# Head pairs of a time-mix layer: chunk matrices as 32x32 blocks on diagonal tiles of the array

**Profiler page.** The page is one execution under the profiler, slowest core; times in us unless marked ns, Lnnn a source line. Parts: engine busy times, 40 slices in busy tenths (PEclk is TensorE's granted clock), DMA queues, the critical chain, the costliest instruction groups (busy, mean ns, idle before and its releaser), DMA issues. The chain is left out here.

```text
span 4365.8 us, 72112 instructions
## 1 busy us (share of the span) xinstructions
PE 3963.4 (91%) x29289; PEld 3759.7 (86%) x29289; DVE 3024.8 (69%) x3965; ACT 1459.2 (33%) x2056; POOL 1466.1 (34%) x778
## 2 busy tenths in 40 slices
PE   5897898899989687979999999999979999999997
PEld 4896787778777567969999999999979999999996
DVE  1565454555355533348997888888868999999996
ACT  1343322222122111142223444444324444434333
POOL 0332323322332120003355444434443444444441
PEclk8998898999899788989999999999999999999998
DMA  8221222222222124222248999999999999999994
GB/s 372 83 90 52 80 77 88 87 96 77 78 96 77 55 71 171 77 81 78 93 158 321 384 385 387 388 374 374 385 345 357 386 375 381 379 384 361 370 357 167
DMA packets 214273, 982.33 MB, mean 225 GB/s; under 512 B 21952, under 2 KB 101952, under 8 KB 106560
## 3 DMA queue, kind: packets, MB, share of 16 engines
q1 hardware_dynamic: 92256, 524.19, 31.6%
q0 software_dynamic: 57984, 409.37, 24.0%
q10 hardware_dynamic: 63840, 46.15, 3.2%
HBM read 917.54 MB, written 62.09 MB: 224 GB/s over the span
## 5 line engine op out<-in xcount | busy, mean ns | idle before, releaser
L93 PE MATMUL PS<-first_HH,tail_WH 128*128 128x352 f32 (+1 forms) x3072 | 977.5, 318 | 46.8 <-DVE first_HL L1751 31.1
L95 PE MATMUL PS<-first_HH,tail_WL 128*128 128x352 f32 (+1 forms) x3072 | 960.8, 313 | 0.0
L94 PE MATMUL PS<-first_HL,tail_WH 128*128 128x352 f32 (+1 forms) x3072 | 958.9, 312 | 0.0
L93 PE MATMUL PS<-dn_BH,tail_WH 128*128 128x352 f32 x2048 | 669.2, 327 | 39.9 <-DVE dn_BL L2331 23.7
L95 PE MATMUL PS<-dn_BH,tail_WL 128*128 128x352 f32 x2048 | 660.6, 323 | 0.0
L94 PE MATMUL PS<-dn_BL,tail_WH 128*128 128x352 f32 x2048 | 658.8, 322 | 0.0
L2307 POOL DMA_INDIRECT dn_VR<-in_v_rows,tail_EI x192 | 436.3, 2272 | 578.0 <-DVEq L2350 556.6
L93 PEld LDWEIGHTS PS<-first_HH,tail_WH 128*128 128x128 f32 x3072 | 585.2, 190 | 50.9 <-issue 31.4
L94 PEld LDWEIGHTS PS<-first_HL,tail_WH 128*128 128x128 f32 x3072 | 586.7, 191 | 0.5
L95 PEld LDWEIGHTS PS<-first_HH,tail_WL 128*128 128x128 f32 x3072 | 583.6, 190 | 0.0
L2056 POOL DMA_INDIRECT up_UR<-in_u_rows,tail_EI x192 | 412.9, 2150 | 504.0 <-DVEq L2137 485.4
(11 more groups left out here) (401 smaller groups left out, 7402.9 us busy)
## 6 DMA issues: line engine op xcount, KB each, us to landing
tail_WR<-in_peer_u SPq DMA_DIRECT2D x128, 1024.0 KB, 9.0
tail_WR<-in_peer_v SPq DMA_DIRECT2D x128, 1024.0 KB, 7.7
mix_RING<-in_w_ada SPq DMA_DIRECT2D x88, 1024.0 KB, 4.9
mix_RING<-in_w_in SPq DMA_DIRECT2D x37, 1024.0 KB, 4.8
tmp_z<-up_ZB ACTq DMA_DIRECT2D x128, 176.0 KB, 7.7
tmp_gd<-up_STG ACTq DMA_DIRECT2D x22, 1024.0 KB, 18.6
dn_GG<-tmp_gd SPq DMA_DIRECT2D x16, 1408.0 KB, 10.5
dn_ZI<-tmp_z SPq DMA_DIRECT2D x128, 176.0 KB, 6.2
```

The costliest lines, as they stand in the source:

```text
L93: nc.tensor.matmul(out, r32(wh), r32(xh), start=first, stop=False)
L94: nc.tensor.matmul(out, r32(wh), r32(xl), start=False, stop=False)
L95: return nc.tensor.matmul(out, r32(wl), r32(xh), start=False, stop=last)
```

**Timings so far.**

| what | before |
|---|---|
| time, median of 3 (lowest to highest) | 4367.6 us (4361.31 to 4368.18) |
| profiled execution, time and span | 4367.31 us, span 4365.8 us |
| PE, DVE, ACT, POOL busy, share of the span | 91%, 69%, 33%, 34% |
| one pair, issue of the POOL store of line 1253 to the next (888.53 to 1035.25 us) | 146.7 us |
| steps 0, 1 and 2 of that pair (939 to 971, to 1005.6, to 1036.5 us) | 32.0, 34.6 and 30.9 us |
| PE busy in them | 27.8, 30.1 and 26.8 us |
| granted TensorE clock in them | 0.89, 0.90 and 0.78 |
| rest of the pair, 1036.5 to 1085.4 us | 48.9 us, PE busy 47.7 us, clock 1.00 |

**Reference program.**

```python
def _wkv_step(S, inp):
    r, w, k, v, kk, kka = inp
    sa = jnp.einsum('bhij,bhj->bhi', S, -kk)
    S = S * w[:, :, None, :] + sa[..., None] * kka[:, :, None, :] + v[..., None] * k[:, :, None, :]
    y = jnp.einsum('bhij,bhj->bhi', S, r)
    return S, y
...
    S, y = lax.scan(_wkv_step, S0.astype(f32), seq)
```

**Patch.** The matrices of a chunk are stored and multiplied as 32x32 blocks (MM, TL, ZS), four blocks on the diagonal tiles of the array in turns, and the states and their updates (SB, SI, GS, K0) as 64x64 blocks on two. VectorE forms the parts of all levels in one multiplication; LT on GpSimd, and the transposition at level 0, are gone, in place of which TensorE computes the transposed product directly. The products for R2 and Y0 go to the PSUM banks of the state updates and are read with those at the end of a step. In the sample step, the last modulation product and scan products stand between the closing products.

```diff
+    TL = m.sb("TL", [P, 2, 6, 2, CH_CHUNK])
     R2 = m.sb("R2", [P, 2, P])
     Y0 = m.sb("Y0", [P, 2, P])
-    GS = m.sb("GS", [P, 8, P])
-    K0 = m.sb("K0", [P, 8, P])
-    SB = m.sb("SB", [P, 9, P])
-    SI = m.sb("SI", [P, 8, P])
+    GS = m.sb("GS", [P, 8, 64])
+    K0 = m.sb("K0", [P, 8, 64])
+    SB = m.sb("SB", [P, 9, 64])
+    SI = m.sb("SI", [P, 8, 64])
...
-            nc.tensor.matmul(PS[:, 7, CH_CHUNK * n:CH_CHUNK * n + CH_CHUNK], SB[:, n, :],
-                             R2[:, n // 4, 32 * (n % 4):32 * (n % 4) + 32], start=True, stop=True)
-            nc.tensor.matmul(PS[:, 7, 256 + P * (n % 2):256 + P * (n % 2) + P], GS[:, n, :], SB[:, n, :],
-                             start=True, stop=True).then_inc(s_done, 1)
+            for h in range(2):
+                nc.tensor.matmul(PS[head[h], 7, CH_CHUNK * n:CH_CHUNK * n + CH_CHUNK], SB[head[h], n, :],
+                                 R2[head[h], n // 4, chunk[n % 4]], start=True, stop=True)
+            at = 256 + 64 * (n % 2)
+            for h in range(2):
+                mm = nc.tensor.matmul(PS[head[h], 7, at:at + 64], GS[head[h], n, :], SB[head[h], n, :],
+                                      start=True, stop=True)
+            mm.then_inc(s_done, 1)
 
...
-                for c, kind in enumerate((KB_, KK_)):
+                for c in range(4):
                     for h in range(2):
-                        rows = slice(64 * h, 64 * h + 64)
-                        mm = nc.tensor.matmul(PS[:, 2 * x + h, 256 * c:256 * c + 256], chan_view(kind, x, step)[rows],
-                                              two_kinds(rows, KA_, x, step), start=True, stop=True)
-                        if c == 1:
-                            mm.then_inc(mm_prod, 1)
+                        nc.tensor.matmul(PS[chunk[c], 2 * x + h, A_AT:A_AT + CH_CHUNK],
+                                         chan_view(KA_, x, step)[head[h], chunk[c]],
+                                         chan_view(KB_, x, step)[head[h], chunk[c]], start=True, stop=True)
+                for k, kind in enumerate((KB_, KK_)):
+                    for c in range(4):
+                        for h in range(2):
+                            mm = nc.tensor.matmul(PS[chunk[c], 2 * x + h, 64 * k:64 * k + 64],
+                                                  chan_view(kind, x, step)[head[h], chunk[c]],
+                                                  two_kinds(head[h], KA_, x, step)[:, :, chunk[c]], start=True, stop=True)
+                mm.then_inc(mm_prod, 1)
 
             for x in range(2):
...
+                    for c in range(4):
+                        mm = nc.tensor.matmul(PS[chunk[c], 4 + x, 64 * h:64 * h + 64], MM[chunk[c], 2 * x + h, 1, :],
+                                              TK[chunk[c], x, 2, 64 * h:64 * h + 64], start=True, stop=True)
                 mm.then_inc(x_done, 1)
             if step:
                 pe.wait_ge(gk_ready, u)
...
-            for lv in range(last + 1):
+            for lv in range(1, last + 1):
                 for x in range(2):
-                    pe.wait_ge(lt_ready, n0 + (2 * lv + x + 1))
-                    if lv:
-                        pe.wait_ge(t_ready, n0 + (2 * lv + x - 1))
+                    pe.wait_ge(t_ready, n0 + (2 * lv + x - 1))
                     for h in range(2):
-                        q = 2 * x + h
-                        if lv == 0:
-                            mm = nc.tensor.transpose(PS[:, 2 * x, P * h:P * h + P], LT[:, 0, q, :], IDENT[:])
-                        else:
-                            mm = nc.tensor.matmul(PS[:, 2 * x, P * h:P * h + P], LT[:, lv % 2, q, :], TB[:, 0, q, :],
+                        for c in range(4):
+                            at = Z_AT + CH_CHUNK * h
...
                     pe.wait_ge(z_ready, n1 + (2 * lv + x - 1))
                     for h in range(2):
-                        q = 2 * x + h
                         if lv < last:
-                            nc.tensor.matmul(PS[:, 2 * x + 1, P * h:P * h + P], TB[:, 1, q, :], ZS[:, q, :],
-                                             start=True, stop=True)
-                        mm = nc.tensor.matmul(PS[:, 2 * x + 1, 256 + P * h:256 + P * h + P], ZS[:, q, :], TB[:, 1, q, :],
-                                              start=True, stop=True)
+                            for c in range(4):
+                                nc.tensor.matmul(PS[chunk[c], 2 * x + 1, Z_AT + CH_CHUNK * h:Z_AT + CH_CHUNK * h + CH_CHUNK],
+                                                 TL[chunk[c], x, 1, h, :], ZS[chunk[c], 2 * x + h, :],
+                                                 start=True, stop=True)
+                        at = Z_AT + 2 * CH_CHUNK + CH_CHUNK * h
+                        for c in range(4):
+                            mm = nc.tensor.matmul(PS[chunk[c], 2 * x + 1, at:at + CH_CHUNK],
+                                                  ZS[chunk[c], 2 * x + h, :], TL[chunk[c], x, 1, h, :],
+                                                  start=True, stop=True)
                     mm.then_inc(t_done, 1)
                 if step:
...
-                    mm = nc.tensor.matmul(PS[:, 4 + x, P * h:P * h + P], TB[:, 1, 2 * x + h, :], AXX[:, 2 * x + h, :, :],
-                                          start=True, stop=True)
+                    for c in range(4):
+                        mm = nc.tensor.matmul(PS[chunk[c], 4 + x, P * h:P * h + P], TL[chunk[c], x, 1, h, :],
+                                              AXX[chunk[c], 2 * x + h, :, :], start=True, stop=True)
                 mm.then_inc(aw_done, 1)
+                if step == 2:
+                    pe_modulation(pe, i, 7, 4 * x, 4 * x + 4)
+                    pe_scan(pe, i, 1, 4 + x)
 
...
+                for c in range(4):
+                    for h in range(2):
+                        nc.tensor.matmul(PS[head[h], c, at:at + CH_CHUNK], AW[chunk[c], x, 0, h, :],
+                                         MM[chunk[c], 2 * x + h, 0, :], start=True, stop=True)
+                at += CH_CHUNK
+                for c in range(4):
+                    for h in range(2):
...
+                                              MM[chunk[c], 2 * x + h, 2, :], start=False, stop=True)
+                if step == 2:
+                    pe_modulation(pe, i, 7, 8 + 4 * x, 12 + 4 * x)
+                    pe_scan(pe, i, 1, 6 + x)
+
             for x in range(2):
-                at = 256 * x
+                at = P * x
                 for c in range(4):
...
-                                     start=True, stop=True)
+                    for h in range(2):
+                        nc.tensor.matmul(PS[head[h], c, at:at + 64], AW[chunk[c], x, 0, h, :], TK[chunk[c], x, 0, head[h]],
+                                         start=True, stop=True)
+                at += 64
                 for c in range(4):
...
+                        nc.tensor.matmul(PS[head[h], c, at:at + 64], TK[chunk[c], x, 0, head[h]], AW[chunk[c], x, 1, h, :],
+                                         start=True, stop=False)
                 for c in range(4):
-                    mm = nc.tensor.matmul(PS[:, c, at + P:at + 2 * P], TK[chunk[c], x, 1, :], TK[chunk[c], x, 2, :],
-                                          start=False, stop=True)
+                    for h in range(2):
+                        mm = nc.tensor.matmul(PS[head[h], c, at:at + 64], TK[chunk[c], x, 1, head[h]],
...
-                    for lv in range(LEVELS[step]):
-                        for x in range(2):
-                            if lv >= 2:
-                                pool.wait_ge(t_ready, per_level(i, step, 0) + (2 * lv + x - 3))
-                            G.tensor_tensor(LT[:, lv % 2, 2 * x:2 * x + 2], MM[:, 0, 2 * x:2 * x + 2, :],
-                                            bcast(LM[:, lv, :], 1, 2), ALU.mult)
-                            pool.drain().then_inc(lt_ready, 1)
...
-            for q in range(4):
-                dve.wait_ge(mm_prod, 4 * u + (q + 1))
-                V.tensor_tensor(MM[:, :, q, :], PS[:, q, :].rearrange("p (k t) -> p k t", k=4), MASK[:],
+            n0, n1 = per_level(i, step, 0), per_level(i, step, 1)
+            for x in range(2):
+                dve.wait_ge(mm_prod, 2 * u + (x + 1))
+                prod = PS[:, 2 * x:2 * x + 2, 0:P].rearrange("p h (k t) -> p h k t", k=4)
+                V.tensor_tensor(TL[:, x, 1:6], bcast(prod[:, :, 0], 1, 5), bcast(LC[:, 0:5], 2, 2), ALU.mult)
+                V.tensor_tensor(TL[:, x, 0], PS[:, 2 * x:2 * x + 2, A_AT:A_AT + CH_CHUNK],
+                                bcast(LC[:, 5], 1, 2), ALU.mult)
+                dve.drain()
+                V.tensor_tensor(TL[:, x, 0:2], TL[:, x, 0:2], bcast(bcast(MC[:, 3], 1, 2), 1, 2), ALU.add)
+                dve.drain().then_inc(t_ready, 1)
+                V.tensor_tensor(MM[:, 2 * x:2 * x + 2], prod[:, :, 1:4], bcast(MC[:, 0:3], 1, 2),
                                 ALU.mult).then_inc(mm_ready, 1)
...
```

(148 more changed lines are left out.)

60 lines of the change are left out of this document (21 added, 39 removed).

**After the run.** Change in run time: -1.7%.

The changed kernel takes 4298.0 us (median) against 4367.9 us in the same comparison: 0.9827 of the time before, 95% interval 0.9801 to 0.9853, so faster by 1.7%, clear of the noise but under 2%. Of its four executions three took 4285.6 to 4301.7 us (median 4294.3), and one, at a lower clock, took 10203.3 us; it is in the median and not in the ratio.

What follows compares the result with a forecast made beforehand. TensorE bounds the head pairs through short chains waiting for other engines; 4 us gained per prompt step and 2 in the sample step, less 3 us of transfer waits, net 7 a pair, 56 for eight: 4310 us, range 4210 to 4385.

Steps and rivals of the forecast that it cites:

- the closing products: At the end of a step, behind the inversion: forecast to grow by 2.5 us.
- the sum: Head pairs: 4 us gained per prompt step, 2 in the sample step, 3 lost to transfer waits; net 7 a pair.
- The chances: For the whole kernel: faster 0.75, same 0.07, slower 0.18.
- waiting and not arithmetic: TensorE in the head pairs: 704 small records cost about 20 us against 16 for 200 now, so only waits shrink.
- the price of a small record: TensorE's small matmuls: 29 ns each, from eight records starting within 0.23 us, so 704 take about 20 us.
- a level: One level of a step: 3.4 us to about 2.7; the first, at low clock, gains 2 more.
- the stretch from the products to the first Z: Start of a step: 6.8 us to about 5, with LT and the transposition gone and VectorE's operands smaller.
- the wait for the modulation's single buffer: Modulation products already wait 0.38 us for their transfer; shorter intervals add an estimated 3 us for a pair.
- the branch of cheap records: Small records overlap further, to 15 ns; products halve and the kernel takes about 4210 us, held by the transfers.
- The other side: Small records cost 40 ns: 7 us more per prompt step, 5 per sample step, about 4460 us; slower given 0.18.

**Why the time was right and the sum was not.**

The forecast was 4310 us, and 4298.0 was measured. The sum behind it does not hold: two of its terms were far off, in opposite directions, and two were missing. That the time came out is luck: in a pair TensorE's busy time fell by 19 us, far more than the sum had, and waits for transfers (8.9 us more) and stops (5.8 us more) that it had too small or not at all took most of that back. The chances were off as well: a change of under 2% counts as the same time, to which I gave 0.07, with 0.75 for faster, though 4310 us is itself a gain of only 1.3%.

**The main cause of the gain is shorter products on TensorE, not shorter waits.** The prediction took what is gained to be waiting and not arithmetic. The profile says the reverse. In the stretch of the eight pairs TensorE's busy time fell from 1052.6 us (421 to 1625 us) to 900.0 us (421 to 1555 us), by 152.6 us, while its idle time rose from 151.4 to 234.1 us. The products of the inversion (Z, T, and the transposition of before) alone went from 281.5 to 112.2 us. The waits for GpSimd that the change removed were 32.9 us, and the wait for VectorE's blocks grew by 21.0. With a second modulation buffer, putting 1152 records of large products that nothing reads in front of Z and T, with all removed waits still removed, took the kernel from 4213.8 to 4440.2 us: the products were not in anyone's shadow. Two kernels agree on what that busy time is worth. With two buffers, the inversion's products kept TensorE busy for 112.5 us; with the tiles one after the other, 162.6 us, and the kernel took about 43 us more; with the large products in front, 355.5 us, and it took 226 us more: about nine tenths of the added busy time each, the first with a margin of some 20 us. At that rate the 169 us that the change took away are worth some 150 us, an estimate, which is nearly all of the 154 us that the change and a second buffer gain together.

**The term that was mis-sized: the price of a small record.** I read 29 ns from the closing products of before, whose records on 32-row tiles have 128 columns (a record is one of the two that a matmul leaves in the trace), and took it as what any small record costs, so that the 704 small records of a step would cost as much as the 200 large ones of before, or more. With 32 columns on the diagonal tiles in turns it is 9 ns at the full clock. So a level fell from 3.37 to 1.57 us (forecast: 2.7), the stretch from the products to the first Z from 6.82 to 3.85 us (forecast: 5), and the closing products (those behind the inversion, for the outputs and the state updates), for which I added 2.5 us, went from 4.20 us (966.78 to 970.98) to 4.46 (939.78 to 944.24), part of that at the lower clock. The Trainium skill, page "TensorE: Matmul & The Clock Gate", section "Wait — 56ns, not 53.3ns?", states that starts of matmuls never come closer than about 25 ns however few the columns; this trace disagrees, with 9 ns on four tiles and 19 ns on one. The same page's "Measured speedup vs the span model" gives about 4 ns from tile to tile; the groups of T products in turns here came down to a mean of 8 to 9 ns.

**The turns of the tiles are part of it, and the smaller one.** With the products of one tile after the other, 19 ns a record, the kernel took 0.9747 of the time before, in turns 0.9648, both with two modulation buffers: about 43 us. Four records of 19 ns still cost less than the one large record whose place they take, of 0.11 us: eight of those begin within 0.89 us in a level of the kernel before, from the first of these lines to the second. With the single buffer the same edit showed only 17 us, within the noise, because longer products shorten the wait for the transfer (74.4 to 41.6 us).

```profile
956.10 0.39 PE L1022 MATMUL PS<-rw_PREP,rw_TB 128*128 128x128 f32 x2
...
956.99 0.39 PE L1022 MATMUL PS<-rw_PREP,rw_TB 128*128 128x128 f32 x2
```

**What took the gain back was named, and was sized at a third.** I put the wait for the modulation's single buffer at 3 us for a pair; it is 8.9 (from 3.6 to 74.4 us in eight pairs). The next transfer starts only when the product before it has ended and takes 5.1 us (median from issue to landing), and the shorter levels no longer cover that. A second buffer of 8 KB per partition brought the kernel from 0.9827 to 0.9648 of the time before: it is as large as the whole measured gain. The prediction had this in the branch of cheap records, "held there by the transfers", but gave 4210 us for it; that is what the kernel takes without the hold.

**Not in the sum: stops of TensorE without a recorded wait,** 3.7 us before and 50.3 after. They begin with the small products, and 87 more instruction packets are read. In one stop (925.67 to 927.61 us) the DMA engines were 95% busy with a weight transfer, at 397 GB/s. With two buffers the stops are 82.8 us, and with six of eight modulation transfers of each pair left out 48.5, in a kernel 1.1% faster. With two buffers and the tiles one after the other, as many records but further apart, they are 54.5 us. That instructions arrive late fits all this and is not shown; a share of it does hang on the transfers. The Trainium skill, page "Runtime: NRT & Kernel Launch", section "Instruction fetch mechanics", takes instruction fetch to be hidden behind the pace of issue; if these stops are fetches, this kernel is past that pace.

**Not in the sum: the clock.** In one pair, the granted clock from the start of step 0 to that of step 1 fell from 0.90 to 0.73 (a mean of its two levels, 1.2 and 2.4 GHz), and in the eight pairs it fell from 0.88 to 0.75; the modulation products of the eight pairs took 132.2 us busy in place of 99.2. Products at the lower clock stand right behind waits of 3 to 4 us, but in front of one of them, of 3.77 us, the clock was 0.50 already (931.37 to 932.09 us). Filling the waits for transfers with products that nothing reads left the time as it was (0.9833 of the time before, against 0.9827): in one place the filling ran at 1.00, and the clock fell to 0.55 for the product behind it. What the clock costs as a whole is open.

**The other side did not come about.** The prediction's way to a slower kernel needed 40 ns for a small record on average. The records with 32 columns begin 9 ns apart in turns, 13 ns at the lower clock, and about 30 ns with the tiles one after the other at the lower clock (eight from 925.33 to 925.57 us). Records with 128 columns were dearer, 49 ns at the lower clock (32 begin from 939.78 to 941.29 us), but they are only 32 of the 704 in a step.

**What to carry to other kernels.**

The price of a small matmul is not to be taken from the smallest one in sight when that one still has four times the columns: compare its spacing with what its own size explains first. When a change shortens the stretches between transfers through a single buffer, hold each new interval against the transfer's time from issue to landing, and give the transfer a second buffer in the same change. An edit that seems to cost nothing may be paid from a wait; take the wait away and measure again.

**What was not expected of the hardware.**

Records of 32x32 float32 products that each last about 0.2 us began 9 ns apart on four diagonal tiles in turns at the full clock, and 19 ns apart even when eight in a row went to one tile. TensorE's stops without a recorded wait rose from 3.7 to 50.3 us once most of its records were small products, up to 4.0 us each. Products put in place of a wait ran unbroken for 2.4 us at a granted clock of 1.00, and the clock still fell to the lower level for the product behind them (1.81 us, against 1.08 at the full clock).
